# An opening in four parts, and weights laid out by the host in whole rows

## What was changed

The host lays out the inputs: tokens, vectors, taps and cached rows come as columns, so that the transposes and their tiles go; the weights of modulation of layer 0 (shift and scale) come as four parts of 2 channel tiles each, every partition's piece of a transfer in one row of 1024 elements; and every unit of 256 columns of dkv, dq, wo, gate, up, down, pw1 and pw2 comes with each partition's piece (up to 2048 elements) in one row. The head units of w_uq and w_ukv and the later modulation weights stay as they were. In the opening the latent products start after the first part instead of the first half, and dkv 0, 1 and 2 advance together over the channel tiles, with the rows of the next part in between. The sums of squares go by channel tiles instead of token tiles, dkv's units are split in two pieces each, and the statistics of the latent part come one product later.

```diff
+MOD_PARTS = 4
+FIRST_SPLITS = (2 * 256, 2 * P)
...
-    o = [("x", t) for t in range(QT)] + ["vec"]
-    o += [("stat", "mix0"), ("turn", "mix0"), ("rb", "mix0"), ("mrow", 0), ("mods", 0), ("mrow", 1), ("mods", 1)]
...
+    o = [("stat", "mix0"), ("turn", "mix0"), ("rb", "mix0"), "mods", ("dkv", 0), ("dkv", 1), ("dkv", 2)]
+    o += [("dq", 0), ("stat", "ck"), ("dq", 1), ("rb", "ck"), "kpstat", ("dq", 2), "kprot", "ctxout", ("dq", 3)]
...
+        def whole(src):
+            n = src.shape[-1]
+            return (n, [(lambda r, n=n: r[:, 0:n], src)])
...
-            units.append((("dq", m), *full(KT, w_dq[0], m * P)))
+            units.append((("dq", m), *whole(dq_tiles[m // 2])))
...
-                    units.append((("gate", l, a), *full(KT, w_gate[l], a * P)))
+                    units.append((("gate", l, a), *whole(gate_tiles[l, a // 2])))
...
-                        units.append((("down", l, a, m), *full(n, w_down[l][f0 * P:(f0 + n) * P], m * P)))
+                        units.append((("down", l, a, m), *whole(down_tiles[l, m // 2, :, f0 * 256:(f0 + n) * 256])))
...
+            def load_part(q):
+                for i in range(KT // 2):
+                    sp.dma_start(MODS[q][i][:], first_mods[q, i]).then_inc(mods_landed[q][i], 16)
...
-            load_mods(0, 0, 0, 512)
+            for i in range(KT // 2):
+                sp.dma_start(X[:, 2 * i:2 * i + 2, :], x_columns[:, 2 * i:2 * i + 2, :]).then_inc(x_landed[i], 16)
+            load_part(0)
...
-                if i == 1:
-                    load_mods(1, 1, 0, 256)
-                    load_mods(1, 2, 256, 256)
-                    filled(sp, ("mrow", 0))
                 if i == 2:
+                    for q in range(1, MOD_PARTS):
+                        load_part(q)
                     load_late()
...
-            for t in range(QT):
-                ps = begin(("x", t))
-                if t == 0:
-                    hold_clock(ps, HOLD)
-                pe.wait_ge(x_landed[t], 16)
-                for k in range(KT):
-                    ins = tr(flat(ps)[:, k * P:(k + 1) * P], XROWS[:, t, k * P:(k + 1) * P], EYE[:])
-                ins.then_inc(mm_done, 1)
...
+            hold_clock(begin("mods"), HOLD)
             ps = begin(("stat", "mix0"))
+            for k in range(KT):
+                if k % 2 == 0 or k == KT - 1:
+                    pe.wait_ge(sem("sq_made"), SQ_BASE["mix0"] + (k + 1) // 2 + 1)
+                g, e = k % GROUPS, k // GROUPS
+                for bank, a, b in ((0, 0, 512), (1, 512, TOK)):
+                    ins = mm(ps[COLG * g:COLG * (g + 1), bank, 0:b - a], ONES[:, 0:COLG], XSQ[:, k, a:b], start=(e == 0), stop=(e == 1))
+                if k in (1, 3):
+                    hold_clock(tile2("mods"), HOLD // 2)
...
+            def part_rows(q):
+                rows = tile2("mods")
+                for i in range(KT // 2):
+                    pe.wait_ge(mods_landed[q][i], 16)
                     for g in range(GROUPS):
+                        ins = mm(rows[COLG * g:COLG * (g + 1), 0, 0:256], SC[:, 2 * i + g // 2, :], MODS[q][i][:, g // 2, g % 2, :],
+                                 start=(i == 0), stop=(i == KT // 2 - 1))
+                ins.then_inc(sem("part_rows"), 1)
...
-            first_rows()
-            hold_clock(turn_first(), HOLD + 2)
+            part_rows(0)
+            latent = [begin(("dkv", 0))]
+            hold_clock(latent[0], HOLD // 2)
+            spread(("rb", "mix0"), diagn, DIAGS["mix0"])
+            turn_part(0)
+            hold_clock(latent[0], HOLD + HOLD // 2)
...
+            for k in range(KT - 2):
+                if k == 2:
                     unit_begin(("dkv", 0))
+                    unit_begin(("dkv", 2))
+                latent_wait(k)
+                for m in range(KVT + 1):
+                    latent_product(m, k)
+                    if k % 2 and m == 0:
+                        turn_part(k // 2 + 1)
+                if k % 2 == 0:
+                    part_rows(k // 2 + 1)
+            for m in range(KVT + 1):
+                for k in range(KT - 2, KT):
+                    latent_wait(k)
+                    latent_product(m, k)
...
+def layout(i):
...
+        "first_mods": first.transpose(4, 0, 2, 1, 3, 5),
...
+    def pairs(w):
+        k, n = w.shape
+        return w.reshape(k // P, P, n // 256, 256).transpose(2, 1, 0, 3).reshape(n // 256, P, -1)
```

More of the change, by code:

```diff
@@ L187, in ffn_steps, with program @@
     return steps
-def program(nc, x_prompt, x_sample, cache_ckv, cache_kpe, c, c_ctx, w_mod, b_mod, norm_mix, norm_ffn,
-            w_dq, q_norm, w_uq, w_dkv, kv_norm, w_ukv, q_hn, k_hn, w_o, w_pw1, b_pw1, w_dw, b_dw,
-            ln_g, ln_b, w_pw2, b_pw2, w_gate, w_up, w_down, y_columns, new_ckv, new_kpe):
+def program(nc, x_columns, vectors, first_mods, dkv_tiles, tap_columns, cache_columns, w_mod, dq_tiles, w_uq, w_ukv, wo_tiles,
+            glu_tiles, pw2_tiles, gate_tiles, up_tiles, down_tiles, y_columns, new_ckv, new_kpe):
     T = tile_order()
@@ L223, in program @@
         WL = sb("WL", [P, 2, UNIT], R_WL, F32R)
[L224 to L227, removed]
+        mods_at = [R_HH, R_HH + 4096, R_HL, R_HL + 4096] + [R_HID + 4096 * i for i in range(12)]
+        MODS = [[sb(f"MODS{q}_{i}", [P, 2, 2, 256], mods_at[4 * q + i]) for i in range(KT // 2)] for q in range(MOD_PARTS)]
+        MROW = sb("MROW", [P, 2, 256], R_T[5])
         MODA = [sb(f"MODA{i}", [P, 512], (R_WH, R_WL)[i // 2] + (i % 2 * UNIT + 1536) * 4) for i in range(ROW_SLOTS)]
@@ L236, in program @@
         RSTD = sb("RSTD", [P, TOK], R_T[7])
-        XSQ = [sb(f"XSQ{t}", [P, KT, P], R_T[0] + 4096 * t) for t in range(QT)]
+        XSQ = sb("XSQ", [P, KT, TOK], R_T[0])
         MIXROW = sb("MIXROW", [P, TOK], R_T[0])
-        XROWS = sb("XROWS", [P, QT, D], R_HID)
-        CROWS = sb("CROWS", [P, KVL + P], R_P)
-        TAPROWS = sb("TAPROWS", [TAPS, D], R_P + 2048)
+        CACHE = sb("CACHE", [P, KVT, PAST], R_P + 8192)
         CQH = sb("CQH", [P, QLT, TOK], R_HID, F32R)
@@ L372, in program @@
         z_added = [sem(f"z_added{j}") for j in range(ACT_TAPS - 1)]
-        mods_landed = [[sem(f"mods_landed{h}_{k}") for k in range(KT // 2)] for h in range(3)]
-        x_landed = [sem(f"x_landed{t}") for t in range(QT)]
+        mods_landed = [[sem(f"mods_landed{q}_{i}") for i in range(KT // 2)] for q in range(MOD_PARTS)]
+        x_landed = [sem(f"x_landed{i}") for i in range(KT // 2)]
         mod_landed = [sem(f"mod_landed{i}") for i in range(BG_SLOTS)]
@@ L410, in program @@
         units = []
[L412 to L417, removed]
+        def whole(src):
+            n = src.shape[-1]
+            return (n, [(lambda r, n=n: r[:, 0:n], src)])
+        units.append((("dkv", 0), UNIT, [(lambda r: r[:, 0:UNIT], dkv_tiles[:, 0:UNIT])]))
+        units.append((("dkv", 2), KT * P, [(lambda r: r[:, 0:KT * P], dkv_tiles[:, UNIT:UNIT + KT * P])]))
         for m in range(0, QLT, 2):
-            units.append((("dq", m), *full(KT, w_dq[0], m * P)))
+            units.append((("dq", m), *whole(dq_tiles[m // 2])))
         for h in range(HEADS):
@@ L428, in program @@
         for m in range(0, KT, 2):
-            units.append((("wo", m), *full(KT, w_o[0], m * P)))
+            units.append((("wo", m), *whole(wo_tiles[m // 2])))
         def ffn_units(l):
@@ L433, in ffn_units @@
                 if kind == "pair":
-                    units.append((("gate", l, a), *full(KT, w_gate[l], a * P)))
-                    units.append((("up", l, a), *full(KT, w_up[l], a * P)))
+                    units.append((("gate", l, a), *whole(gate_tiles[l, a // 2])))
+                    units.append((("up", l, a), *whole(up_tiles[l, a // 2])))
                 else:
@@ L438, in ffn_units @@
                     for m in range(0, KT, 2):
-                        units.append((("down", l, a, m), *full(n, w_down[l][f0 * P:(f0 + n) * P], m * P)))
+                        units.append((("down", l, a, m), *whole(down_tiles[l, m // 2, :, f0 * 256:(f0 + n) * 256])))
         ffn_units(0)
         for i in range(KT):
-            g = [(lambda r, j=j: r.rearrange("p (k n) -> p k n", k=KT)[:, :, j * P:(j + 1) * P],
-                  cols(w_pw1[0], j * D + i * P, P)) for j in range(2)]
-            units.append((("glu", i), UNIT, g))
+            units.append((("glu", i), *whole(glu_tiles[i])))
         for m in range(0, KT, 2):
-            units.append((("pw2", m), *full(KT, w_pw2[0], m * P)))
+            units.append((("pw2", m), *whole(pw2_tiles[m // 2])))
         ffn_units(1)
@@ L581, in load_late @@
                 late(ROT[:], const["rot"])
[L582 to L587, removed]
-                for k in range(KT):
-                    w = w_mod[0, k * P:(k + 1) * P, 0:2 * D].rearrange("p (c n) -> p c n", c=2)
-                    c = 512 * h + c0
-                    sp.dma_start(MODS[h][k][:, :, c0:c0 + n], w[:, :, c:c + n]).then_inc(mods_landed[part][k // 2], 16)
+                late(WTAP[:], tap_columns)
```

(245 more changed lines are left out.)

40 lines of the change are left out of this document (2 added, 38 removed).

## The program it belongs to

```python
def modulation(cond, w_mod, b_mod):
    m = jax.nn.silu(cond) @ w_mod + b_mod
    return jnp.split(m[..., None, :], 6, axis=-1)

def mla_compress(h, w_dq, q_norm, w_uq, w_dkv, kv_norm, q_hn):
    B, T, _ = h.shape
    cq = rms_norm(h @ w_dq, q_norm)
    q = rms_norm((cq @ w_uq).reshape(B, T, N_HEADS, QK_DIM), q_hn)
    kv = h @ w_dkv
    ckv = rms_norm(kv[..., :KV_LORA], kv_norm)
    kpe = kv[..., KV_LORA:]
    return q, ckv, kpe
...
    for l in range(DEPTH):
        sh1_c, sc1_c, g1_c, sh2_c, sc2_c, g2_c = modulation(c_ctx, w_mod[l], b_mod[l])
        sh1_s, sc1_s, g1_s, sh2_s, sc2_s, g2_s = modulation(c, w_mod[l], b_mod[l])
        hp = rms_norm(xp, norm_mix[l]) * (1.0 + sc1_c) + sh1_c
        hs = rms_norm(xs, norm_mix[l]) * (1.0 + sc1_s) + sh1_s
...
def swiglu(h, w_gate, w_up, w_down):
    return (jax.nn.silu(h @ w_gate) * (h @ w_up)) @ w_down
```

## Baseline

| what | before |
| --- | --- |
| time, median of 3 runs (lowest to highest) | 1549.65 us (1546.88 to 1550.1) |
| the profiled execution: its time, its span | 1549.1 us, 1547.3 us |
| TensorE (PE), VectorE (DVE), ScalarE (ACT) busy | 98%, 75%, 48% of the span |
| DMA packets, and those under 2 KB | 140,835, 120,137 |
| bytes moved | 178.15 MB, mean 115 GB/s |

### One profiled run, no edit

One profiled execution on the slowest core, in us unless ns is written; L12 is line 12 of the kernel. 1 busy time (PEld: TensorE's weight loads), 2 busy tenths in 40 slices (PEclk: granted clock), 3 DMA queues, 4 the chain that ended last, 5 costly groups with the idle time before them and its releaser, 6 DMA issues.

```text
span 1547.3 us, 26759 instructions
## 1 busy us (share of the span) xinstructions
PE 1519.2 (98%) x10667; PEld 1446.1 (93%) x10667; DVE 1154.5 (75%) x2125; ACT 739.9 (48%) x1351; POOL 140.2 (9%) x224
## 2 busy tenths in 40 slices
PE   8989999999999999999999999999999999999999
PEld 6989888899989999999999999989998999999999
DVE  5657877865897886787688999987788468468464
ACT  4435555553754154145235766775465335335331
POOL 0010111000010111111100022230001000000000
PEclk9999999999999999999999999999999999999999
DMA  9332332122234543633523389874314222222212
GB/s 332 112 110 62 107 103 88 37 82 82 83 113 134 164 164 124 204 110 130 168 78 90 88 175 176 180 140 116 110 54 152 95 69 87 92 69 87 91 55 96
DMA packets 140835, 178.15 MB, mean 115 GB/s; under 512 B 12929, under 2 KB 120137, under 8 KB 139688
## 3 DMA queue, kind: packets, MB, share of 16 engines
q1 hardware_dynamic: 119392, 109.68, 22.2%
q0 software_dynamic: 20992, 66.66, 16.9%
q10 hardware_dynamic: 328, 0.10, 0.0%
HBM read 148.93 MB, written 2.79 MB: 98 GB/s over the span
## 4 chain that ended last, share of the span: by engine, by line
PE 71%; DVE 16%; ACT 5%; DMA 5%; issue 3%; SPq 1%; POOL 0%; ACTq 0%; DVEq 0%; POOLq 0%
PE PS L745 12%; PE PS L747 12%; PE PS L750 12%; PE PS L822 9%; PE PS L824 9%; PE PS L823 9%; DVE YACC L2685 5%; DMA ZACC<-ZTAP 3%; PE PS L1140 1%; PE PS L879 1%; DMA MODS<-in_w_mod 1%; DVE WL L1952 1%; PE PS L1095 1%; DVE TMP L2143 1%; DVE WL L1979 1%
## 5 line engine op out<-in xcount | busy, mean ns | idle before, releaser
L2276 DVE SCALAR_TENSOR_TENSOR X<-PS,MODV,X 128x128 f32<-128x128 f32 (+2 forms) x240 | 90.6, 433 | 152.9 <-PE PS L750 152.8
L822 PE MATMUL PS<-HH,WH 128*128 128x320 f32 x608 | 190.4, 313 | 1.6 <-ACT P L1704 1.6
L824 PE MATMUL PS<-HH,WL 128*128 128x320 f32 x608 | 187.2, 308 | 0.0
L823 PE MATMUL PS<-HL,WH 128*128 128x320 f32 x608 | 186.9, 307 | 0.0
L1979 DVE TENSOR_TENSOR WL<-RAW,WH 128x512 fp32r<-128x512 f32 x202 | 136.9, 686 | 48.7 <-ACT WH L1429 48.0
L1429 ACT ACTIVATE WH<-RAW 128x512 fp32r<-128x512 f32 x202 | 117.6, 621 | 104.6 <-PE PS L750 100.7
L745 PE MATMUL PS<-HIDH,WH 128*128 128x320 f32 x704 | 161.3, 309 | 0.7 <-DVE HIDL L2204 0.7
L747 PE MATMUL PS<-HIDL,WH 128*128 128x320 f32 x704 | 161.0, 309 | 0.0
L750 PE MATMUL PS<-HIDH,WL 128*128 128x320 f32 x704 | 161.0, 309 | 0.0
L1429 ACT ACTIVATE WH<-S 128x512 fp32r<-128x512 f32 x152 | 92.3, 623 | 98.6 <-DVE S L1969 98.6
L1979 DVE TENSOR_TENSOR WL<-S,WH 128x512 fp32r<-128x512 f32 x152 | 103.6, 688 | 44.2 <-ACT WH L1429 43.6
(11 more groups left out here) (400 smaller groups left out, 3571.9 us busy)
## 6 DMA issues: line engine op xcount, KB each, us to landing
RAW<-in_ffn_w_gate SPq DMA_DIRECT2D x22, 1024.0 KB, 5.3
RAW<-in_ffn_w_up SPq DMA_DIRECT2D x22, 1024.0 KB, 5.6
MODB<-in_w_mod POOLq DMA_DIRECT2D x72, 256.0 KB, 5.0
RAW<-in_ffn_w_down SPq DMA_DIRECT2D x24, 768.0 KB, 4.4
MODA<-in_w_mod POOLq DMA_DIRECT2D x48, 256.0 KB, 3.6
BGW<-in_w_mod POOLq DMA_DIRECT2D x24, 384.0 KB, 3.8
RAW<-in_conv_w_pw SPq DMA_DIRECT2D x16, 512.0 KB, 5.3
WL<-RAW POOLq DMA_DIRECT2D x8, 1024.0 KB, 10.0
```

Of the source, the lines that this page charges most:

```text
L822: mm(out, wh[:, c], xh(k), start=first and k == 0, stop=False, skip_group_check=True)
L823: mm(out, wh[:, c], xl(k), start=False, stop=False, skip_group_check=True)
L824: ins = mm(out, wl[:, c], xh(k), start=False, stop=k == HALF_K - 1, skip_group_check=True)
L2276: ins = V.scalar_tensor_tensor(out=X[:, m, t:t + b - a], in0=tile2(n)[:, bank, a:b], scalar=g, in1=X[:, m, t:t + b - a], op0=ALU.mult, op1 ...
```

## On the chip

Run time stayed within half a per cent, up by 0.43%.

The changed kernel takes 1556.03 us (median of nine runs, 1551.52 to 1558.12) beside 1548.76 us before: 7.3 us slower, ratio 1.0043 with a 95% interval of 1.003 to 1.0055. The profiled execution has a span of 1555.5 us.

What follows compares the result with a forecast made beforehand. TensorE was taken to set the end nearly everywhere, DMA bytes the opening. First product 6.5 us earlier, less about 0.6 us of added work, summed to 6 us; layout got 0.5 us, nothing sure. Predicted 1543 us, range 1538 to 1547.5.

Steps and rivals of the forecast that it cites:

- The start of the first product: Opening: 2.1 MB fewer modulation weights ahead of the first latent product start it near 24 us, 6.5 us earlier.
- The work behind the first product: From the first product to the end of the latent projection: work almost unchanged, costing about 0.6 us.
- The clock: Opening, way to end slower: granted clock stays lower for the first 10 us of products, costing 5 us; slower 0.06.
- The layout of the weights: Other weights: transfers of 1 KB rows become 8 KB rows, given 0.5 us, nothing sure; TensorE waits for none.
- The larger packets: Convolution: they delay each of the 14 accumulating transfers by 0.5 us, 7 us; part of the slower outcome, 0.06.
- losing case: Lower clock in the opening (5 us) plus delayed convolution transfers (7 us) give about 1555 us; slower by over 0.2%: 0.06.

## Review

### Why the prediction was wrong

The forecast was 1543 us, 6 us faster; the kernel became 7.3 us slower (1556.03 us beside 1548.76). The main cause is the place of the later parts of the modulation in TensorE's order. For each part TensorE makes rows of sums and turns them into columns (the turn); from these VectorE and ScalarE make the two channel tiles that the next products need. With only TensorE's order changed, so that the rows and the turn of the next part come one channel tile earlier (same data, same work), the changed kernel took 1547.2 us: 0.9982 of the kernel before, measured beside it, where the changed kernel had 1.0043.

- **The start of the first product: the time nearly right, the path to it not.** The forecast said that the bytes ahead of the first latent product decide its start: with one quarter of the modulation weights instead of two they land at 15.5 us, and 8.5 us of rows, copy, turn and clock holding later, near 24 us, the product starts, 6.5 us earlier. The quarter did land at 15.5 us, and the product started at 25.44 us instead of 30.47, 5.0 us earlier. But the weights no longer set this time. The chain runs from 2.76 us on through TensorE's own work (holding products, sums of squares, their turn) and one copy of 0.71 us by ScalarE, and comes to the rows of the first part only at 16.46 us. Behind that two errors in the holding nearly cancelled, which was luck: 48 passes stand there and not 36, and they took 5.66 us (1.54 and 4.12), 0.12 us each, not the 0.17 us that the forecast read where the granted clock was 0.66.

- **The work behind the first product is "almost unchanged": this is the step that failed.** The forecast added up TensorE's products and rows (0.6 us more) and put the waits between the engines at nothing. The stage became 9.65 us longer, 36.86 us instead of 27.21. Between the turn of a part and the first product that needs its tiles stand five operations on VectorE and ScalarE, one after the other: read the turned sums, form the gain, scale, round, take the rest, 3.75 us from 31.39 to 35.14 us. In the kernel before, half of the tiles were ready when the products began, so behind each later turn TensorE had at least five products, or four and a set of rows, 4.4 us or more, before it came to the new tiles, and never waited. With parts of two tiles it has two products, 1.8 us. Three times it stood still for some 2 us, 5.9 us in all. With the turns ahead these waits are gone and the stage takes 28.6 us; the work alone thus costs 1.4 us more than before, not 0.6, in part because the third turn (0.34 us) was left out of the sum.

- **The clock: named in the forecast as the way to lose, and in part right.** The forecast feared 10 us of products at the lower clock. Behind the first wait the granted clock is 0.66 over 35 to 40 us, and two products take 3.50 us instead of 1.76 (0.53 us for a group of matmuls instead of 0.29): that is the lower of the two levels, 1.2 instead of 2.4 GHz. This stretch and the one behind the wait ahead of the next projection cost about 1.7 us each. They came with the idle time: in the kernel with the turns ahead, the products from 24.86 to 53.46 us all run at 0.28 to 0.30 us, save those right behind rows and turns. But the clock did not fall alike in every run of the changed kernel. Its two runs with a mean granted clock of 0.999 took 1551.52 and 1551.65 us, the six with 0.995 or 0.996 took 1555.44 to 1558.12 us. So of the loss about 3 us stay where the clock held, and the rest goes with the clock; this is read from nine runs and not tested by a change.

- **A second wait that the forecast did not see at all.** dkv 0, 1 and 2 now advance together, so the weight slot of dkv 0 and 1 comes free at the very end of the stage. Rounding (1.92 us) and splitting (2.29 us) of the next unit, the first of the projection dq, then have two products to hide behind instead of eight, and TensorE stands for 2.68 us. With three tiles of dkv 2 held back to the end, besides the turns ahead, the wait is gone and the kernel takes 1544.83 us: ratio to the kernel before 0.9964, 5 us faster. That this is near the 6 us of the forecast is partly chance: the first dq product starts 4.25 us earlier (53.84 us instead of 58.09), and the layout of the weights may give some of the rest, which no run shows.

- **The layout of the weights: not contradicted.** The forecast gave it 0.5 us, nothing sure. By itself it gives a ratio of 0.9992 (0.9983 to 1.0001), and with the layout undone and the opening kept the kernel still takes 1557.9 us. A gate unit lands in 4.8 us instead of 5.3. The Trainium skill, Perfetto Trace Analysis, section DMA Optimizations, calls transfers under 2 KB costly and larger ones the first remedy for a kernel that uses much of the memory's bandwidth and is bound by DMA. The trace agrees with the direction, with a landing 0.5 us shorter for 8 KB rows than for 1 KB rows; but TensorE is busy for 98% of the span and none of its long waits was for such a load, so little time follows.

- **The larger packets do not delay other transfers.** The forecast's losing case gave 7 us to the accumulating transfers of the convolution; they land in 3.9 us in both kernels, and VectorE's waits for them fell from 3.9 us in all to 2.2.

The sum by the traces, for the opening: 5.0 us gained, 9.65 us lost up to the end of the latent products (5.9 us of waits for the new tiles, 1.7 us of slow clock, 2.2 us for the third set of rows and its turn, 1.1 us less for the late transposes; 0.9 us not assigned), 2.3 us ahead of dq and 1.5 us for the slow products behind; together 8.4 us. The Trainium skill, Perfetto Trace Analysis, section Optimizing Scalar/DVE Operations, has the sign to look for: Scalar and Vector not saturated, "but are causing bubbles on other engines". The trace agrees: VectorE is busy for 2.38 us of the 5 from 45 to 50 us, and TensorE's waits in the stage end with it. The Trainium skill's remedy there is to break up instructions, which no run here tried; moving TensorE's part of the chain ahead was enough.

Open: the lag grows from 8.4 us at the third dq product to 9.8 us at the load of layer 0's first gate unit. In the two traces the granted clock fell there for longer, 0.71 and 0.61 over 115 to 120 and 120 to 125 us against 0.66 over 110 to 115 us alone in the kernel before, which would be about 1.7 us; no run tests it. About 1.6 us of the lag then come back up to layer 1's first gate unit (8.2 us). The traces point to the layout and to the convolution: from the first of its accumulating transfers to its last sum on VectorE it takes 135.4 to 136.6 us in the four kernels with the layout, and 138.1 and 139.4 us in the kernel before and in the one with only the layout undone. These are one trace each, and the times do not settle it (0.9983 to 1.0001). It is not shown either why the granted clock differs between runs of the same kernel.

### What to carry to other kernels

Before work is cut into smaller parts so that the first one starts earlier, measure the chain from the last operation of a part to the first use of it on the engine that sets the end, and count how much work of that engine stands between them: here 3.75 us of chain over 1.8 us of work cost 5.9 us in three waits, over 3.6 us of work 0.2 us in one, and over 4.4 us none. When products with different weight slots are interleaved, ask which slot comes free last and what must still be made ready in it. A sum of work gives a stage's length only where the order leaves no engine waiting.

### What the runs showed of the hardware

An idle time of some 2 to 2.7 us between products was followed by the lower clock in some places and not in others. Behind 2.68 us ahead of dq the granted clock was 0.66 over 65 to 70 us in the changed kernel, and products took 1.6 us instead of 0.88; behind the same 2.68 us in the kernel with the turns ahead it was 1.00 over 55 to 60 us, and only the first group of matmuls was longer (0.53 us, then 0.29). There TensorE had worked without a gap since 24.86 us; in the changed kernel it had stood still three times in the 30 us before. Nor did it fall at the same wait each time: with only the layout undone, TensorE's order being the same, it was 1.00 over 35 to 40 us and 0.66 over 55 to 60 us, behind the third wait and not the first. The cost of a wait is therefore not a fixed number: here it was the wait alone, or the wait and 1.7 us more.

In the opening the DMA engines were full in both kernels, and longer rows moved more: 349 GB/s at a share of 1.09 for rows of 1 KB (the kernel before, 25 to 30 us), 402 GB/s at 1.06 for rows of 4 KB (the changed kernel, 30 to 35 us).
